# One added wait on GpSimd, and one half of a weight split moved, in the norms of a four-layer diffusion step

## What was changed

GpSimd's addition to chunk 1 waits, in norms 1 to 7, also for the low part of chunk 0 (`h_done` at 4q + 1), that is for VectorE's fourth L1847. And in the two attention layers VectorE's split of the second half of the first `ffn_up` tile goes from ahead of the residual's last quarter to behind `var`, ahead of the wait for the spread roots. No instruction is added or taken away.

```diff
                 dve.tensor_scalar(var[:, :], MISC[:, 0:NS], 1.0, D * EPS, ALU.mult, ALU.add).then_inc(S["xvar_done"], 1)
+                if q % 2 and MIXER[q // 2] != "mlstm":
+                    split_lo(dve, INDEX["ffn_up", q // 2, 0], (1,))
                 dve.wait_ge(S["rbc_mm"], q + 1)
...
                 for t in range(begin, count):
-                    split_lo(dve, n0 + t + 1)
+                    split_lo(dve, n0 + t + 1, (0,) if nk == KD and t + 1 == count else (0, 1))
...
                     pool.wait_ge(S["hm_done"], chunks(q, g))
+                    if q and g == 1:
+                        pool.wait_ge(S["h_done"], 4 * q + 1)
                     t = v3(hf[g % 2][:, :], T)
```

## The computation

```python
for i in range(DEPTH):                                   # 4 layers
    kind, j = i % N_MIXERS, i // N_MIXERS
    mod_c = (sc @ ada_w[i] + ada_b[i]).reshape(6, D_MODEL)
    hc = _rmsnorm(xc, norm_w[i, 0]) * (1.0 + mod_c[1]) + mod_c[0]
    ...                                                  # hl likewise, then the mixer
    xc = xc + mod_c[2] * oc
    hc = _rmsnorm(xc, norm_w[i, 1]) * (1.0 + mod_c[4]) + mod_c[3]
    ...
    xc = xc + mod_c[5] * _conv_ffn(hc, ffn_w_up[i], ffn_conv_w[i], ffn_conv_b[i], ffn_w_down[i])
y_prompt = _rmsnorm(xc, final_norm_w)
```

## Where the time went without the edit

| | us |
|---|---|
| median of 3 runs (lowest, highest) | 1853.62 (1853.53, 1855.74) |
| the profiled execution's own time | 1852.23 |
| its span in the profile | 1850.4 |
| TensorE, matmul busy in it | 1800.7 (97%) |
| VectorE busy | 1389.0 (75%) |
| ScalarE busy | 986.3 (53%) |
| GpSimd busy | 176.0 (10%) |

### Its profile

How to read it: one execution, slowest core, us unless ns; L and a number is a source line. 1 busy time by engine, 2 the same in 40 slices (tenths; PEclk the granted TensorE clock), 3 DMA queues, 4 the chain that set the end, 5 groups by cost and what they waited for, 6 DMA issues and landing times.

```text
span 1850.4 us, 27379 instructions
## 1 busy us (share of the span) xinstructions
PE 1800.7 (97%) x11032; PEld 1497.5 (81%) x11032; DVE 1389.0 (75%) x2064; ACT 986.3 (53%) x1492; POOL 176.0 (10%) x147
## 2 busy tenths in 40 slices
PE   5999999999999989999999999999999999999998
PEld 2988877798888867888977678888888787878888
DVE  3865677668898766999855588988765777769984
ACT  2754444545674454766445466744654445547763
POOL 2100121001000113000101110002100220020001
PEclk8999999999999999999999999999999999999999
DMA  8565656867656757675574776566555645545542
GB/s 369 193 229 194 213 206 227 317 231 283 258 217 216 285 207 288 255 290 189 215 299 179 296 290 277 201 224 258 212 197 175 228 180 213 176 165 200 194 175 84
DMA packets 74175, 421.28 MB, mean 228 GB/s; under 512 B 12384, under 2 KB 18936, under 8 KB 26432
## 3 DMA queue, kind: packets, MB, share of 16 engines
q1 hardware_dynamic: 55440, 392.98, 56.8%
q10 hardware_dynamic: 18608, 26.55, 4.3%
HBM read 408.51 MB, written 10.96 MB: 227 GB/s over the span
## 4 chain that ended last, share of the span: by engine, by line
PE 88%; DVE 6%; issue 2%; ACT 2%; DMA 1%; POOL 1%; POOLq 0%; DVEq 0%; ACTq 0%; SPq 0%
PE ps L652 18%; PE ps L674 9%; PE ps L709 9%; PE ps L655 9%; PE ps L634 6%; PE ps L690 5%; PE ps L712 4%; PE ps L637 3%; PE ps L753 3%; PE ps L620 3%; PE ps L622 3%; PE ps L621 3%; DVE spl_lo L498 1%; DMA raw<-in_stream 1%; PE ps L960 1%
## 5 line engine op out<-in xcount | busy, mean ns | idle before, releaser
L498 DVE TENSOR_TENSOR spl_lo<-raw,spl_hi 128x1024 fp32r<-128x1024 f32 x556 | 691.2, 1269 | 150.8 <-ACT spl_hi L487 149.3
L487 ACT ACTIVATE spl_hi<-raw 128x1024 fp32r<-128x1024 f32 x556 | 574.1, 1053 | 286.8 <-PE ps L712 109.5
L652 PE MATMUL ps<-H,spl_hi 128*128 128x512 f32 x1408 | 444.3, 397 | 3.7 <-DVE H L1847 2.4
L655 PEld LDWEIGHTS ps<-H,spl_lo 128*128 128x128 f32 x1408 | 264.5, 188 | 62.5
L655 PE MATMUL ps<-H,spl_lo 128*128 128x256 f32 x1408 | 276.7, 278 | 0.0
L652 PEld LDWEIGHTS ps<-H,spl_hi 128*128 128x128 f32 x1408 | 214.3, 189 | 18.5 <-issue 16.5
L709 PE MATMUL ps<-G,spl_hi 128*128 128x512 f32 x528 | 165.8, 395 | 0.0
L634 PE MATMUL ps<-B,spl_hi 128*128 128x512 f32 x512 | 160.8, 395 | 0.0
L620 PE MATMUL ps<-H,spl_hi 128*128 128x256 f32 x512 | 149.1, 291 | 5.8 <-DVE H L1852 3.3
L621 PE MATMUL ps<-H,spl_hi 128*128 128x256 f32 x512 | 146.0, 285 | 0.0
L622 PE MATMUL ps<-H,spl_lo 128*128 128x256 f32 x512 | 146.0, 285 | 0.0
(11 more groups left out here) (255 smaller groups left out, 2944.3 us busy)
## 6 DMA issues: line engine op xcount, KB each, us to landing
raw<-in_stream SPq DMA_DIRECT2D x366, 1024.0 KB, 5.0
out_new_C<-c_stage ACTq DMA_DIRECT2D x16, 512.0 KB, 3.8
column<-in_ada_cols SPq DMA_DIRECT2D x16, 512.0 KB, 5.3
ada_b<-in_ada_b ACTq DMA_DIRECT2D x4, 768.0 KB, 9.5
cond_all<-cond_out ACTq DMA_DIRECT2D x3, 1024.0 KB, 4.9
E<-rows_out ACTq DMA_DIRECT2D x8, 256.0 KB, 4.3
Em<-rows_out ACTq DMA_DIRECT2D x8, 256.0 KB, 4.6
x<-in_x ACTq DMA_DIRECT2D x1, 1024.0 KB, 11.7
```

Source lines behind the costliest of these rows:

```text
L487: act.activation(spl_hi[m % SPL][:, :], raw[r % RAW][:, h * HALF:(h + 1) * HALF], ACT.Copy).then_inc(S["hi_done"], 1)
L498: dve.tensor_tensor(spl_lo[m % SPL][:, :], raw[r % RAW][:, h * HALF:(h + 1) * HALF], spl_hi[m % SPL][:, :].bitcast(F32), ALU.subtract).the ...
L652: pe.matmul(banks[:, b * 512:(b + 1) * 512], spl_hi[m % SPL][:, c], H[:, kk * 512:(kk + 1) * 512], start=kk == 0, stop=False, skip_group_c ...
L655: mm = pe.matmul(banks[:, b * 512:b * 512 + TOK], spl_lo[m % SPL][:, c], H[:, kk * 512:kk * 512 + TOK], start=False, stop=kk == KD - 1, sk ...
```

## Expected

TensorE's matmuls, busy 97% of the span, were taken as the bound. Terms 2.3 (added wait), 2.0 (late split) and 0.6 (clock) gave +4.9 us on the median 1853.62, so 1858.5 us, range 1853.5 to 1863.5.

## Timing with the edit

New time over old: 1.0051, so slower.

The changed kernel takes 1862.17 us (median of 6 runs, 1860.45 to 1865.57) against 1853.57 for the kernel before (6 runs, 1853.14 to 1855.74). The ratio is 1.0051, with a 95% interval of 1.0042 to 1.0061: **8.6 us slower**. The forecast was 1858.5 (+4.9), with a range of 1853.5 to 1863.5. The time lies inside the range and the direction is right, but the cost was taken little more than half as large as it is. "Slower by over 0.2%" came true, which had a chance of 0.60.

The account below looks back on a forecast made before the run.

Parts of the forecast that it names:

- Slower by over 0.2%: Whole kernel: measured time above 1857.3 us, given a chance of 0.60.
- The first part's mechanism: Norms 1 to 7: first chunk gains 0.79 us, last chunk and next weight tile come 0.88 us later, less slack.
- worked out at 0.68: Norm 2, second weight tile: 0.88 us of lateness less 0.20 us of slack.
- worked out at 0.23: Norm 6, second weight tile: cost left of 0.88 us of lateness after 0.65 us of slack.
- I take the middle, 0.46, for norms 1, 2, 4, 6 and 7: Second weight tile: one cost between 0.68 and 0.23 us used for all five norms, 2.3 us slower in all.
- The second part's chain: Norms 3 and 5: late split delays the first ffn_up buffer's reload, so TensorE waits at the second fill; 2.0 us slower.
- The earlier variance: Norms 3 and 5: with one split moved away, var ends 0.7 us earlier.
- the power held by the split: GpSimd's power behind var in norms 3 and 5: held by VectorE's split, ending 0.2 us later than before.
- the same load is late by the same 2.85 us: Norm 5, reload of the first ffn_up buffer: 2.85 us late, partly covered by 0.4 us of vanished waiting; cost 0.8.
- The sum of 2.0 for both norms: Norms 3 and 5, late split: 1.2 us and 0.8 us of TensorE delay, bounds -1.4 to +5.7.
- The clock: Norms 3 and 5, around the load stall: low TensorE clock adds 0.3 us each, 0.6 in all.
- the clock stays low: Rival: 1.2 GHz lasts into first chunks of norms 3 and 5, or comes in norm 2; 1861 us and above, chance 0.14.

Follow-up runs that it names:

- the pair with the other order: Kernel before with one ada tile loaded ahead of the first ffn_up tile in norms 3 and 5, with late split 1852.54 us, without it 1852.51 us.
- the run with one fill fewer: Kernel before with the late split, and fills in norms 3 and 5 spread 1, 1, 1, 2 instead of 1, 1, 2, 1: 1856.69 us.
- the run with five waits: Kernel before with GpSimd's added wait on chunk 0's low part in norms 1, 3, 5, 6 and 7 only: 1856.33 us, ratio 1.0017.

## Afterwards

### Why the forecast came out as it did

**The first part's mechanism holds, and where its own slack was read, so does its size.** Norm 2 was worked out at 0.68 and costs 0.69 (two small misses cancel: the weights' first low part is 0.95 us later behind `var` instead of 0.88, and TensorE starts 0.06 us behind it where 0.13 was taken); longest piece, first chunk, end of addition 3 and the idle time at the second tile are all as forecast there. Norm 6 was worked out at 0.23 and costs 0.32, but the place was another, so the nearness is partly luck: its second tile has no idle time before it, and TensorE waits for the last chunk's low part instead (norm 1 likewise, for 0.55 us):

```profile
1291.25 0.39 PE L620 MATMUL ps<-H,spl_hi 128*128 128x256 f32 x1 [0.48 <-DVE H L1854]
```

**One step that failed is "I take the middle, 0.46, for norms 1, 2, 4, 6 and 7".** Norm 1 costs 0.35 and norm 7 0.56 of its own, but norm 4 costs 0.94. In norm 4 TensorE waited at its second tile before the change too:

```profile
941.29 0.50 PE L690 MATMUL ps<-spl_hi,H 128*128 128x512 f32 x1 [0.21 <-DVE spl_lo L498]
```

So there was no slack to hide in, and the delay of the chain came through whole: 0.88 by the forecast's working, 0.94 measured. The five norms' own costs sum to 2.9 us instead of 2.3. Norm 7 has no fill between its chunks, so there the wait moves to a later chunk. TensorE on the changed kernel:

```profile
1666.27 0.70 PE L652 MATMUL ps<-H,spl_hi 128*128 128x512 f32 x2 [1.20 <-DVE H L1849]
...
1669.73 0.89 PE L652 MATMUL ps<-H,spl_hi 128*128 128x512 f32 x2 [1.81 <-DVE H L1854]
```

It starts its first chunk 0.78 us nearer (1.20 instead of 1.98 of waiting), and then waits 1.81 us for chunk 1, where the longest wait for a later chunk was 0.86 us before; the low clock at 1670.1 follows. The parts alone come to 7.6 + 4.3 = 11.9 us by the medians and 8.6 together. By the ratios it is 0.58% against 0.51%, which is within the intervals, so the runs do not show whether the parts add up.

**The second part's chain holds, and stops one link short.** The earlier variance (0.7, shown 0.86 in the pair with the other order), the power held by the split, the load issued behind the split, the 4.8 us to land and TensorE waiting for it are all there. That the power would be held however small it is followed from the rule quoted from the Trainium skill (SBUF — State Buffer, "Who interferes with whom"), and the trace agrees: 1.61 us. The step "the same load is late by the same 2.85 us" took one load as late; everything behind it in SyncE's order is late too, so that the second tile stalls once more, 0.71 us, and in norm 3 this second tile sets the price, as the run with one fill fewer shows. Norm 3 was taken at 1.2 and costs 2.0 with this part alone, norm 5 at 0.8 and costs 2.25. The sum of 2.0 for both norms stands against 4.3 measured. That norm 5 comes out at 0.85 in the changed kernel, near the 0.8 of the forecast, is luck: its low stretch fell on the work ahead of the stall.

**The clock was the term most under-sized, and it had the wrong places.** 0.6 us was taken, in norms 3 and 5 only. The profiles of the changed kernel show four stretches that the kernel before has not, at 680, 950, 1056 and 1670; the first three cost 3.9 us and the last 0.9, together 4.8. In norm 3 the stretch moved onto the second fill and the first chunks as well. The forecast's rival "the clock stays low" named this, with a stall ahead of the second tile in norm 2 as its place. It wasn't there, but in other places. The rule of the Trainium skill that the forecast quoted (TensorE: Matmul & The Clock Gate, "Part 1: The HAM clock gate"), that idle TensorE brings the lower level, fits with norm 3, where the level fell at the end of a stall of 2.65 us. But a stall of 1.94 us in the run with norm 4's wait alone, and stalls of 1.20, 1.52 and 0.80 us in norm 7 of the run with five waits, were at full clock, so a stall does not bring it each time.

**What stays open** is what decides a single stretch. The same kernel repeats its stretches at the same places of the program (two profiles of each of the two kernels), while a kernel with a small change elsewhere may gain one far ahead of its edit. The stretches at 680 and 1056 stand behind waits of TensorE in the attention (1.1 and 2.0 us) that the kernel before has too, as long as now, with no low clock behind them. No kernel here changed the clock and nothing else. So the clock's share in the 8.6 us is read from profiles that lie above the median, and is not isolated; how much of the 3.7 us between forecast and result is the clock's cannot be said.

Neither did anything beat the kernel before: of the variants that keep a piece of the idea, two came out level (the addition held by two pieces only, the split with the other order), the rest slower.

### What to carry to other kernels

Here a wait that spared the first consumer moved about the same time to the last one. Work out the slack at the place where the bound engine meets the chain *last*, which was the second weight tile in two norms and the last chunk in two others, norm by norm, and do not take a middle over places with different slack (0.20 us in norm 2, none in norm 4). When the last reader of a buffer is moved, find the load that it releases and then all loads behind it in the issuing queue; holding that one load back cost 5.6 us, and giving the late buffer to a load with more time brought the price of the moved split down from 4.3 us to none. Before costs in one norm are put down to a wait, look whether a low-clock stretch lies in it: norm 7 seemed to cost 1.49 us and cost 0.56.

### What the runs showed of the hardware

- GpSimd's power of 128 x 2 numbers takes 0.70 us by itself and 1.61 when VectorE has started a low part of 128 x 1024 just before it, in three kernels alike (735.74, 730.81 and 731.41). In the first the split ends at 736.80 and the power 0.55 us later, that is 0.15 less than its own length.
- From 430 us on, two executions of one kernel agree closely: the second profile of the kernel before is late by 2.1 us at 430 us and by 2.0 to 2.3 at each later norm. Differences between runs of one kernel, as far as these profiles show, arise mostly in the first 430 us.
- Between 50 and 1840 us a stretch at 1.2 GHz lasted 3.4 us each time and came back at the same place of the same program in both pairs of profiles, with TensorE busy in 3.09 to 3.40 us of it in the six windows above. It cost 1.4 to 1.5 us at 680 and behind norm 4, 0.9 to 1.1 at 1046 to 1056, and 0.9 in norm 7.
- Of three loads of 1 MB that are issued within 0.9 us, the first lands 4.7 us later, the second 6.9 and the third 10.2 (4.9, 7.0 and 10.2 in the changed kernel).
